# Activation rows padded from 520 to 528 floats, and the two parts of a matmul pair cut at 256 instead of 260 tokens

### What is the reference?

```python
def short_conv_mixer(h, prev, w_in, conv_w, conv_b, w_out):
    bg, cg, u = jnp.split(h @ w_in, 3, axis=-1)
    y, st = causal_conv(cg * u, prev, conv_w, conv_b)
    return (bg * y) @ w_out, st

def conv_ffn(h, prev, w_up, conv_w, conv_b, w_down):
    up, st = causal_conv(h @ w_up, prev, conv_w, conv_b)
    u, g = jnp.split(up, 2, axis=-1)
    return (jax.nn.silu(g) * u) @ w_down, st
...
    for l in range(DEPTH):
        h, gate = modulated_norm(x, c, mod_w[l, 0], mod_b[l, 0], norm_g[l, 0])
        if l < N_A:
            o, st = short_conv_mixer(h, conv_a_prev[l], a_w_in[l], ...)
        else:
            ...  # kv = hk @ w_kv; qg = h @ w_qg; attention; @ w_out
        x = x + gate * rmsnorm(o, norm_g[l, 1])
        h, gate = modulated_norm(x, c, mod_w[l, 1], mod_b[l, 1], norm_g[l, 2])
        o, st = conv_ffn(h, ffn_prev[l], ffn_w_up[l], ffn_conv_w[l], ffn_conv_b[l], ffn_w_down[l])
        x = x + gate * rmsnorm(o, norm_g[l, 3])
```

### What was edited?

A row of h_hi, h_lo, act_hi and act_lo becomes 528 floats (2112 bytes, 33 times 64); the last 8 are never read. The two parts of each pair are tokens 0 to 255 and 256 to 519, so 256 and 264 columns, in the units, in the gate projection and in the sums of squares of the norms. The number of matmuls and their summed columns stay. Other tiles move to make room: qs shares the place of ts, cm and cd go into the place of st, and the start of ksT and of the last vld tiles moves down by 512 bytes.

```diff
-HALF = NT // 2
+CUT = NP // 2
+PARTS = ((0, CUT), (CUT, NT))
+ROW = (NT + 15) // 16 * 16
...
-PSO = 512 - HALF
+PSO = 512 - CUT
...
-        h_hi, h_at = place("h_hi", (128, KT, NT), f32r)
-        h_lo = keep("h_lo", 128, KT, NT, dt=f32r)
+        h_hi, h_at = place("h_hi", (128, KT, ROW), f32r)
+        h_lo = keep("h_lo", 128, KT, ROW, dt=f32r)
...
-        act_hi = put("act_hi", 128, FH, NT, dt=f32r)
-        act_lo = put("act_lo", 128, FH, NT, dt=f32r)
+        act_hi = put("act_hi", 128, FH, ROW, dt=f32r)
+        act_lo = put("act_lo", 128, FH, ROW, dt=f32r)
...
-                    for hh in range(2):
-                        last = mm(pn[:, PSO + HALF * hh:PSO + HALF * (hh + 1)], ones[:, :], o[:, k, HALF * hh:HALF * (hh + 1)],
+                    for hh, (a, b) in enumerate(PARTS):
+                        last = mm(pn[:, PSO + a:PSO + b], ones[:, :], o[:, k, a:b],
...
                     for w, hs in ((w_hi[s], (hi, lo)), (w_lo[s], (hi,))):
                         for h in hs:
-                            for c in range(2):
-                                last = mm(pu[slot][:, PSO + HALF * c:PSO + HALF * (c + 1)], w[:, k, :],
-                                          h[:, k, HALF * c:HALF * (c + 1)],
+                            for a, b in PARTS:
+                                last = mm(pu[slot][:, PSO + a:PSO + b], w[:, k, :], h[:, k, a:b],
                                           start=(k == 0 and w is w_hi[s] and h is hi),
                                           stop=(k == kk - 1 and w is w_lo[s]))
```

More of the change, by code:

```diff
@@ L161, in decoder_step @@
         hfs = [hf[0], hf[1], sq]
-        ts = keep("ts", 128, KT, NS)
+        ts, ts_at = place("ts", (128, KT, NS))
         st, st_at = place("st", (88, 5, 128))
@@ L214, in decoder_step @@
         Hb = [put(f"Hb{s}", 128, 512) for s in range(4)]
-        qs = put("qs", 128, KT, NS)
+        qs = place("qs", (128, KT, NS), f32, ts_at)[0]
         mn = put("mn", 128, 4)
@@ L242, in decoder_step @@
         pgb = [put(f"pgc{s}", 128, 2, 256) for s in range(4, 8)]
-        assert put.pos[0] <= h_at + 2 * KT * NT * 4
+        assert put.pos[0] <= h_at + 2 * KT * ROW * 4
         put = layer(n_at + 3 * NT * 4 + KT * 48 * 4)
@@ L254, in decoder_step @@
         vblk = put("vblk", 128, 2, 512)
-        cm = put("cm", 128, 64)
-        cd = put("cd", 128, 64)
+        cm = place("cm", (128, 64), f32, st_at + 1920)[0]
+        cd = place("cd", (128, 64), f32, st_at + 1920 + 256)[0]
         put = layer(n_at + 6 * NT * 4)
@@ L280, in decoder_step @@
         pTm = put("pTm", 128, 4, NS, 32)
-        assert put.pos[0] <= a_at + 4608
-        put = layer(a_at + 4608)
+        assert put.pos[0] <= a_at + 4096
+        put = layer(a_at + 4096)
         ksT = [put(f"ksT{s}", 128, 2, 512) for s in range(3)]
         ksT.append(place("ksT3", (128, 2, 512), f32, n_at + 4 * NT * 4)[0])
-        put = layer(a_at + 4608)
+        put = layer(a_at + 4096)
         vld += [put(f"vld{s}", 128, 4, 256) for s in range(5, NS)]
@@ L691, in norm_sum @@
                     pe.wait_ge(S[name], value)
-                    for hh in range(2):
-                        last = mm(pn[:, PSO + HALF * hh:PSO + HALF * (hh + 1)], ones[:, :], src[:, HALF * hh:HALF * (hh + 1)],
+                    for hh, (a, b) in enumerate(PARTS):
+                        last = mm(pn[:, PSO + a:PSO + b], ones[:, :], src[:, a:b],
                                   start=(src is sq), stop=(src is not sq))
@@ L935, in _ @@
                     for h in hs:
-                        for c in range(2):
-                            last = mm(pu[1][0:48, PSO + HALF * c:PSO + HALF * (c + 1)], w[:, k, :],
-                                      h[:, k, HALF * c:HALF * (c + 1)], start=(k == 0 and w is wg_hi and h is h_hi),
+                        for a, b in PARTS:
+                            last = mm(pu[1][0:48, PSO + a:PSO + b], w[:, k, :], h[:, k, a:b], start=(k == 0 and w is wg_hi and h is h_hi),
                                       stop=(k == KT - 1 and w is wg_lo))
@@ L1227, in mix_in @@
                         hold(act, S["mixed"], j + 1)
-                        fn(act_hi[:, bass.ds(j, 1), :].rearrange("p o n -> p (o n)"), hf[0][:, :], ACT.Copy).then_inc(S["mix_hi"], 1)
+                        fn(act_hi[:, bass.ds(j, 1), 0:NT].rearrange("p o n -> p (o n)"), hf[0][:, :], ACT.Copy).then_inc(S["mix_hi"], 1)
                     if not last_turn or u < 4:
@@ L1296, in body @@
                     hold(act, S["af_ready"], j + 1)
-                    fn(act_hi[:, bass.ds(i, 1), :].rearrange("p o n -> p (o n)"), af[:, :], ACT.Copy)\
+                    fn(act_hi[:, bass.ds(i, 1), 0:NT].rearrange("p o n -> p (o n)"), af[:, :], ACT.Copy)\
                         .then_inc(S["act_hi_done"], 1)
@@ L2048, in mix @@
                         pool.wait_ge(S["mix_hi"], j + 1)
-                        g.tensor_tensor(act_lo[:, bass.ds(j, 1), :].rearrange("p o n -> p (o n)"), hf[0][:, :],
-                                        act_hi[:, bass.ds(j, 1), :].rearrange("p o n -> p (o n)").bitcast(f32), ALU.subtract)\
+                        g.tensor_tensor(act_lo[:, bass.ds(j, 1), 0:NT].rearrange("p o n -> p (o n)"), hf[0][:, :],
+                                        act_hi[:, bass.ds(j, 1), 0:NT].rearrange("p o n -> p (o n)").bitcast(f32), ALU.subtract)\
                             .then_inc(S["mix_lo"], 1)
@@ L2081, in body @@
                     pool.wait_ge(S["act_hi_done"], j + 1)
-                    g.tensor_tensor(act_lo[:, bass.ds(i, 1), :].rearrange("p o n -> p (o n)"), af[:, :],
-                                    act_hi[:, bass.ds(i, 1), :].rearrange("p o n -> p (o n)").bitcast(f32), ALU.subtract)\
+                    g.tensor_tensor(act_lo[:, bass.ds(i, 1), 0:NT].rearrange("p o n -> p (o n)"), af[:, :],
+                                    act_hi[:, bass.ds(i, 1), 0:NT].rearrange("p o n -> p (o n)").bitcast(f32), ALU.subtract)\
                         .then_inc(S["act_lo_done"], 1)
```

### Where does the old version spend its time?

One profiled execution on the slowest core, in us unless ns is written; L12 is line 12 of the kernel. 1 busy time (PEld: TensorE's weight loads), 2 busy tenths in 40 slices (PEclk: granted clock), 3 DMA queues, 4 the chain that ended last, 5 costly groups with the idle time before them and its releaser, 6 DMA issues.

```text
span 1618.2 us, 32501 instructions
## 1 busy us (share of the span) xinstructions
PE 1511.9 (93%) x12225; PEld 1368.6 (85%) x12225; DVE 789.6 (49%) x1459; ACT 609.6 (38%) x1067; POOL 330.3 (20%) x336
## 2 busy tenths in 40 slices
PE   4899998899999999999988999997989999999996
PEld 3799996799999999889757755565949999999995
DVE  2534435666515664362132277656275663266634
ACT  3423333533323333252242266643353342233422
POOL 0011122011101112300003389951211110011120
PEclk9899999899999999999998899999989999999998
DMA  8523337333332333623963214643562333233321
GB/s 291 175 79 91 91 117 263 115 91 91 104 91 79 91 96 108 227 74 102 225 188 66 93 28 131 194 120 89 183 233 78 88 101 92 83 91 90 110 72 59
DMA packets 270472, 193.81 MB, mean 120 GB/s; under 512 B 32771, under 2 KB 236851, under 8 KB 270245
## 3 DMA queue, kind: packets, MB, share of 16 engines
q1 hardware_dynamic: 267761, 184.38, 38.1%
q10 hardware_dynamic: 2628, 8.33, 1.5%
HBM read 186.80 MB, written 10.45 MB: 122 GB/s over the span
## 4 chain that ended last, share of the span: by engine, by line
PE 77%; POOL 8%; DVE 8%; ACT 3%; SPq 2%; issue 1%; DMA 1%; DVEq 0%; ACTq 0%
PE pu L783 67%; POOL Pb L2120 8%; PE pu L719 2%; DVE x L1678 1%; PE pn L703 1%; PE pu L731 1%; PE pn L901 1%; DVE nt L1677 1%; PE pm L719 1%; DVE rstd L1645 1%; DVE nt L1658 1%; DMA xs<-in_x_prompt 1%; DVE Ss L1868 0%; DVE h_lo L1668 0%; PE pn L950 0%
## 5 line engine op out<-in xcount | busy, mean ns | idle before, releaser
L783 PE MATMUL pu<-h_hi,w_hi 128*128 128x260 f32 x2240 | 457.9, 286 | 21.0 <-DVE h_lo L1668 17.1
L783 PE MATMUL pu<-h_hi,w_lo 128*128 128x260 f32 x2240 | 454.5, 285 | 0.0
L783 PE MATMUL pu<-h_lo,w_hi 128*128 128x260 f32 x2240 | 454.4, 285 | 0.0
L783 PEld LDWEIGHTS pu<-h_hi,w_hi 128*128 128x128 f32 x2240 | 349.2, 191 | 28.1 <-issue 19.7
L783 PEld LDWEIGHTS pu<-h_hi,w_lo 128*128 128x128 f32 x2240 | 348.9, 190 | 0.0
L783 PEld LDWEIGHTS pu<-h_lo,w_hi 128*128 128x128 f32 x2240 | 348.6, 190 | 0.0
L1694 DVE TENSOR_TENSOR w_lo<-w_raw,w_hi 128x1024 fp32r<-128x1024 f32 (+1 forms) x164 | 215.7, 1316 | 245.3 <-ACT w_hi L1144 210.4
L1144 ACT ACTIVATE w_hi<-w_raw 128x1024 fp32r<-128x1024 f32 (+1 forms) x158 | 175.9, 1117 | 62.2 <-PE pu L783 62.2
L783 PE MATMUL pu<-act_hi,w_hi 128*128 128x260 f32 x832 | 167.8, 283 | 0.1
L783 PE MATMUL pu<-act_hi,w_lo 128*128 128x260 f32 x832 | 167.5, 283 | 0.0
L783 PE MATMUL pu<-act_lo,w_hi 128*128 128x260 f32 x832 | 167.3, 282 | 0.0
(11 more groups left out here) (313 smaller groups left out, 1634.4 us busy)
## 6 DMA issues: line engine op xcount, KB each, us to landing
w_raw<-in_ffn_w_up SPq DMA_DIRECT2D x88, 512.0 KB, 3.8
mw_z<-in_mod_w SPq DMA_DIRECT2D x14, 2048.0 KB, 13.0
w_raw<-in_ffn_w_down SPq DMA_DIRECT2D x32, 704.0 KB, 4.4
w_raw<-in_a_w_in SPq DMA_DIRECT2D x24, 512.0 KB, 3.7
mw_w<-in_mod_w SPq DMA_DIRECT2D x6, 2048.0 KB, 12.5
mw_h<-in_mod_w SPq DMA_DIRECT2D x4, 2048.0 KB, 11.0
w_raw<-in_w_kv SPq DMA_DIRECT2D x12, 512.0 KB, 3.6
w_raw<-in_a_w_out SPq DMA_DIRECT2D x8, 512.0 KB, 3.5
```

Source lines behind the costliest of these rows:

```text
L783: last = mm(pu[slot][:, PSO + HALF * c:PSO + HALF * (c + 1)], w[:, k, :], h[:, k, HALF * c:HALF * (c + 1)], start=(k == 0 and w is w_hi[s] ...
```

### How fast was the old version?

| | |
|---|---|
| time, median of 3 runs | 1619.73 us (1617.88 to 1622.1) |
| span of the profiled execution | 1618.2 us |
| PE busy | 1511.9 us, 93% |
| PE weight loads busy | 1368.6 us, 85% |
| DVE / ACT / POOL busy | 789.6 / 609.6 / 330.3 us |
| HBM over the span | 122 GB/s |

### What was predicted before the run?

The prediction took TensorE to bound the kernel where the change acts, with gapless matmuls 120 ns apart. From 1619.7 us it took off 15 us for block reads saved, giving 1604 us, range 1583 to 1622.

### Did it help?

Change in run time: +0.57%.

The kernel got slower: 1629.32 us against 1619.73 us, a ratio of 1.0057 with a 95% interval of 1.0042 to 1.0072. The forecast was 1604 us. One of the seven executions of the kernel after ran in a slower state (1703.2 us, at a granted clock of 0.83) and is not in the ratio.

The account below looks back on a forecast made before the run.

Parts of the forecast that it names:

- At 2.4 GHz 260 columns are 108 ns, so about 11.5 ns of each matmul are something else: Dense trunk matmuls start 120 ns apart; the forecast asked whether the 11.5 ns depend on where the operand begins and ends.
- reads in whole blocks of 32 bytes: Moving operand of each pair: 65 blocks with 256 and 264 columns against 66; 3.3 ns a pair, 15 us in all.
- The case that it named and passed over: Trunk matmuls: overhead fixed per matmul and weight load, nothing gained, 1619 us; chance of within 0.3% was 0.42.
- A block read saved was to bring 3.3 to 6.7 ns a pair: Trunk pairs: one block fewer saves 3.3 ns (32-byte blocks, 15 us in all) or 6.7 ns (64-byte, 31 us).
- A penalty for a start off 64 bytes must be small: Trunk matmuls: odd k tiles would be slower than even ones, but two neighbouring k take 0.72 us each.
- Nearly all of a gain would reach the end: Whole kernel: time saved in the TensorE-bound trunk shortens the total almost fully; 15 us taken.
- The other side: Whole kernel: fixed overhead keeps 1619 us, or 1625 if something cost; chances 0.42 within 0.3%, 0.06 slower.
- the slower case: Whole kernel: moved tiles or the longer second part cost something, giving 1625 us; chance of slower 0.06.

### Why was the prediction wrong?

**The main cause.** Nothing was gained on the reads of the moving operand, and a new distance between two addresses cost some 9 us. In the phases that read h_hi and h_lo (6720 of the 9216 matmuls of the trunk) the matmuls start about 121.3 ns apart after the change and 120.1 before. With the cut put back to 260 and 260 columns, and the padded rows and every tile left in place, the distance is 120.0 ns, those phases are 8.9 us shorter and the kernel takes 1620.2 us, where the change took 1629.3. It isn't the cut as such (alone: 120.1 ns, 1622.5 us), nor the padded rows, nor the alignment (cut at 272, all on 64 bytes: 120.0 ns, 1619.2 us). Moving the weight tiles by 32 bytes, with all that lies behind them, and leaving these rows on their 64 bytes brought 120.0 ns and 1618.1 us; moving the rows by 32 bytes and leaving the weights brought 120.0 ns and 1620.4 us, in the same sequence of distances. So with this row length and cut the slow pitch hangs on the distance between two addresses, that of the moving rows and that of the weights, and not on either alone. That it is their reads that disturb each other is the likely reading; no trace shows a read.

**"At 2.4 GHz 260 columns are 108 ns, so about 11.5 ns of each matmul are something else": true, and misread.** The forecast looked for a share of the 11.5 ns in the moving operand, as reads in whole blocks of 32 bytes, and took 15 us from there. This is the step that failed: every operand on 64 bytes with the cut at 272 gave 120.0 ns, as before, and the change itself gave 1.1 ns more on average over these phases and not 1.7 ns less. The case that it named and passed over, that the 11.5 ns are fixed, is what was measured from 248 to 272 columns (114.8 and 125.2 ns, which is the columns and 11.5 to 12 ns). What the 11.5 ns are is told only in part by the runs.

Every matmul here brings its own load of 128 columns of fp32 weights, and such a pair has a floor. With the moving parts cut to 128 columns the starts were 111.7 ns apart, not 65. The kernel before shows the floor as well: 16 matmuls of 9 columns on full 128-column weights take 1.95 us, which is (1.95 - 0.25) / 15 = 113 ns from start to start. PE in order of time, kernel before:

```profile
53.95 1.95 PE L731 MATMUL pu<-sel,nt 128*128 128x9 f32 x16
```

The Trainium skill ("TensorE: Matmul & The Clock Gate", section "LDWEIGHTS (loading the stationary operand)") puts a weight load at its columns divided by 1.2, in ns, which for 128 columns is an estimate of 106.7 ns; the 109 to 113 ns seen here under matmuls of 9 and of 128 columns lie 2 to 6 ns above it. Its section "Back-to-back issue gap" says that in a stream of loads and matmuls both set the spacing, and gives about 81 ns at 128 columns; at 128 columns the load sets it here, the figure doesn't hold (111.7 ns with fp32 operands), and the measurement decides.

So a load of about 110 ns and a stream of 108.3 ns run side by side, and they settle at about 120 ns and not at 110. Where the stream is much longer than the load, next to nothing is added: the plain fp32 matmuls of the norms over 260 columns start 219 ns apart in the kernel before, and those over 512 columns (`pn<-pcT,vblk`) 429 ns at their closest, which is twice the time of their columns at 2.4 GHz and 2.3 ns in both. That speaks for the load as the source of the 11.5 ns, and is no proof, for the operands are of another type. Against a plain tie of load and stream stands the half clock. There the 128-column matmuls start 213 ns apart, again within 4 ns of the stream, and yet the starts of the kernel before are 215 and 218 ns apart, 216.7 on average, which is 260 columns at 1.2 GHz and nothing more; with 256 and 264 columns they are 213.3 and 220.0. The 11.5 ns are there at the full clock alone, and why is open. The matmuls of the trunk in the kernel before, in a stretch at 0.51 of the clock (19 of them in 4 us, where at the full clock it is 835 in 100 us):

```profile
860.00:864.00 4.00, 4.00 (x19) 4.00 (x20) 0.51 0.00 0
```

**A block read saved was to bring 3.3 to 6.7 ns a pair: nothing of it showed.** With all operands on 64 bytes and the cut at 272 a pair took 240.0 ns, with none on 64 bytes (rows 32 bytes later) 240.0 ns, and with rows of 520 and 260 columns 240.2 ns. The largest gain in any kernel that computes the same was in the act phases, 0.2 to 0.7 ns a matmul with padded rows. With 260 and 260 columns they had 0.5 of it, so it isn't tied to the 64 bytes either.

**A penalty for a start off 64 bytes must be small: right in its result,** from too coarse a view. The 0.72 us for each of two k are an average over a sequence that ran from 114 to 127 ns by slot, and was the same in every unit. Such a repeating sequence, that no difference in work explains, was the sign that start distances were set by something that a change of address could shift.

**"Nearly all of a gain would reach the end": right, for the loss.** Against the kernel that differs in the cut alone, 8.9 us more in the phases on h_hi and h_lo became 9.0 us of the span.

**The other side was priced too low.** A fixed overhead would have kept the time near 1619 us, and the slower case had 1625 us and a chance of 0.06, for moved tiles. Tiles moved against each other, together with the cut, were the mechanism, at 8 to 9 us. Of the six arrangements that compute the same, the changed kernel and five around it, five lie between 1618 and 1623 us and one, the change, at 1629; that it hit the slow one was chance, which no row of the kernel before told. The range should have been near 1619 and open on both sides.

**What stays open.** Why this distance of addresses costs 1.3 ns more than the others isn't shown. Nor is addressing all of it: with one row for all k the same instructions on the same tiles ran at 116.67 ns in the kv phase and at 120.4 ns in most of mix_in and in the up phases, and mix_in went from 116.7 to 120.4 ns after some 6 us of other matmuls, so what went before counts too. The columns alone don't tell the half clock either: with the cut at 272 the long part took 233.3 ns there, 6.7 more than its columns, and the 248-column part 206.8, its columns. The kernel after has a stretch outside the trunk's phases that was longer in its profiled execution (5.0 us ahead of the kv phase, at a granted clock of 0.81 and not 0.92); the run with only the padded rows had most of that too (3.5 us, at 0.85) and was no slower than before.

### What carries over to other kernels?

Compare the stream of a matmul with the load of its weights before shaving either: where a 128-column fp32 weight load (110 ns here) came with every matmul of about 260 columns (108 ns), neither the start nor the block structure of the moving operand was the lever; fewer loads per column could be one, which wasn't tried. In such a stream, padding or moving a tile shifted the pitch of thousands of matmuls by 1%, so try a few offsets of the weights against the rows (32 bytes were enough here) rather than argue from alignment, and time the whole kernel each time. Take the pitch from counts over 100 us or from single start times, since mean durations (286 against 287 ns here) hardly show it.

### What did the hardware show beside that?

- Half of the columns made the kernel 705 us slower than the kernel after. With 128-column matmuls back to back, PE had no gap. The full clock held under them from 97 to 257 us (800 matmuls in 90 us). It fell to 0.50 at 285 us, behind a norm, where that of the kernel before fell too (284 us), came back for 14 us, fell again at 309 us amid matmuls without a gap, and this time stayed at 0.50 for 662 us (0.62 on average over the run), so that starts went from 111.7 to 213 ns apart. The full-column kernel, just as free of gaps, keeps 0.97. It is one execution, and its operands hold other values too; that the missing columns brought the clock down is likely and not shown apart from that.
- The rows at 32 bytes more and the weights at 32 bytes more gave the same sequence of 24 distances, turned by one k. The distance from weight tile to row grows by 2112 - 512 = 1600 bytes with each k, which is 64 modulo 256, and the two runs are 64 bytes apart in that distance; before the change it grew by 1568, which is 32 modulo 256, and the sequence repeated after 48 matmuls, which is eight k.
- The lowest pitch of all, 116.67 ns in the 576 matmuls of the kv phase and the 384 of attn_out, came in a kernel whose rows all had one address. It would be worth 3.4 x 9216 = 31 us over the trunk if it could be had at will; this wasn't tried.
